# Where a unit of moving weights begins in its place in SBUF: 64 bytes in, or 128

### Which function is being tuned?

```python
h = rms_norm(x, pre_mix_norm[l])
proj = h @ w_in[l]
(hq, hf, hi, hg, mq, mk, mv, dq, dkv, iq, ik, iw, gates) = jnp.split(proj, splits, axis=-1)
...
merged = (g[:, :, 0] * (y_a @ w_branch_a[l])
          + g[:, :, 1] * (y_b @ w_branch_b[l])
          + g[:, :, 2] * (y_c @ w_branch_c[l]))
x = x + rms_norm(merged @ w_out[l], post_mix_norm[l])
h2 = rms_norm(x, pre_ffn_norm[l])
gate, up = jnp.split(h2 @ w_ffn_in[l], 2, axis=-1)
x = x + rms_norm((jax.nn.silu(gate) * up) @ w_ffn_out[l], post_ffn_norm[l])
```

### What does the change do?

Units of the blocks `hi`, `mv`, `hg`, `out0`, `out1`, `fgu`, `down0` and `down1` begin at word 32 of their place (128 bytes) in `raw`, `wh` and `wl`, in place of word 16 (64 bytes). The blocks `lat`, `idx` and `uv`, and all blocks with stationary weights, stay. Instructions, their order, sizes and waits are the same.

```diff
 START, PLACE = 16, 1024 + 64
+
+BEGIN = {n: 32 for n in ("hi", "mv", "hg", "out0", "out1", "fgu", "down0", "down1")}
...
         def halves_of(ring, i, u):
 
             w = UNITS[u][2]
-            if BLOCKS[UNITS[u][0]][0] in APART:
-                return ring[:, i].rearrange("p (k n) -> p k n", k=2)[:, :, 0:w]
-            return ring[:, i, START:START + 2 * w].rearrange("p (k n) -> p k n", k=2)
+            name = BLOCKS[UNITS[u][0]][0]
+            if name in APART:
+                a = BEGIN.get(name, 0)
+                return ring[:, i].rearrange("p (k n) -> p k n", k=2)[:, :, a:a + w]
+            a = BEGIN.get(name, START)
+            return ring[:, i, a:a + 2 * w].rearrange("p (k n) -> p k n", k=2)
 
         def place(ring, i, u):
 
-            if BLOCKS[UNITS[u][0]][0] in APART:
+            name = BLOCKS[UNITS[u][0]][0]
+            if name in APART:
                 return halves_of(ring, i, u)
-            return ring[:, i, START:START + 2 * UNITS[u][2]]
+            a = BEGIN.get(name, START)
+            return ring[:, i, a:a + 2 * UNITS[u][2]]
```

### Where does the old version spend its time?

One profiled execution on the slowest core, in us unless ns is written; L12 is line 12 of the kernel. 1 busy time (PEld: TensorE's weight loads), 2 busy tenths in 40 slices (PEclk: granted clock), 3 DMA queues, 4 the chain that ended last, 5 costly groups with the idle time before them and its releaser, 6 DMA issues.

```text
span 457.8 us, 8894 instructions
## 1 busy us (share of the span) xinstructions
PE 450.4 (98%) x3742; PEld 419.3 (92%) x3742; DVE 312.3 (68%) x416; ACT 246.7 (54%) x359; POOL 57.7 (13%) x76
## 2 busy tenths in 40 slices
PE   8999999999999999999999999999999999999994
PEld 7899998999789999999999888999999999888883
DVE  4676699999638767596559886876565565743532
ACT  6678487338476757544453463854445544443410
POOL 2721012566530100000000000000000000000000
PEclk9999999999999999999999999999999999999999
DMA  7998656544534454669766555655666576756202
GB/s 277 386 326 224 183 178 190 179 137 144 174 103 139 140 183 138 186 191 327 212 190 191 179 179 171 203 185 188 191 208 195 187 194 204 232 198 188 88 0 92
DMA packets 38615, 85.60 MB, mean 187 GB/s; under 512 B 3376, under 2 KB 4912, under 8 KB 38576
## 3 DMA queue, kind: packets, MB, share of 16 engines
q1 hardware_dynamic: 37856, 84.26, 58.3%
q10 hardware_dynamic: 720, 0.79, 0.5%
HBM read 83.79 MB, written 1.25 MB: 186 GB/s over the span
## 4 chain that ended last, share of the span: by engine, by line
PE 96%; DVE 1%; DMA 1%; ACT 1%; SPq 0%; issue 0%; DVEq 0%
PE bank L1485 58%; PE bank L1491 29%; PE bank L1658 1%; PE bank L1517 1%; DMA raw<-w_stream 1%; PE bank L1670 1%; PE bank L1698 1%; PE bank L1645 1%; PE bank L1625 1%; PE bank L1616 1%; DVE wl L861 1%; PE bank L1526 1%; PE bank L1562 0%; PE bank L1567 0%; PE bank L1564 0%; PE bank L1671 0%
## 5 line engine op out<-in xcount | busy, mean ns | idle before, releaser
L861 DVE TENSOR_TENSOR wl<-raw,wh 128x1024 fp32r<-128x1024 f32 (+1 forms) x150 | 186.0, 1270 | 32.0 <-ACT wh L537 31.9
L537 ACT ACTIVATE wh<-raw 128x1024 fp32r<-128x1024 f32 (+1 forms) x150 | 154.7, 1048 | 98.1 <-PE bank L1485 70.5
L1485 PE MATMUL bank<-hTh,wh 128*128 128x256 f32 x672 | 187.7, 279 | 0.0
L1485 PE MATMUL bank<-hTl,wh 128*128 128x256 f32 x672 | 185.7, 276 | 0.0
L1485 PE MATMUL bank<-hTh,wl 128*128 128x256 f32 x672 | 185.7, 276 | 0.0
L1485 PEld LDWEIGHTS bank<-hTh,wh 128*128 128x128 f32 x672 | 126.2, 188 | 1.1 <-issue 0.7
L1485 PEld LDWEIGHTS bank<-hTh,wl 128*128 128x128 f32 x672 | 126.2, 188 | 0.2
L1485 PEld LDWEIGHTS bank<-hTl,wh 128*128 128x128 f32 x672 | 126.1, 188 | 0.0
L1420 POOL TENSOR_TENSOR st<-st 128x1 f32<-128x1 f32 x4 | 2.2, 555 | 282.4 <-DVE st L1324 166.4
L1491 PE MATMUL bank<-wh,hTh 128*128 128x512 f32 (+1 forms) x88 | 34.3, 389 | 0.1
L1491 PE MATMUL bank<-wl,fTh 128*128 128x512 f32 x88 | 34.2, 389 | 0.0
(11 more groups left out here) (229 smaller groups left out, 557.8 us busy)
## 6 DMA issues: line engine op xcount, KB each, us to landing
raw<-w_stream SPq DMA_DIRECT2D x146, 512.0 KB, 4.0
raw<-w_stream SPq DMA_DIRECT2D x4, 328.0 KB, 7.1
x<-x_in SPq DMA_DIRECT2D x4, 256.0 KB, 4.6
raw<-w_stream SPq DMA_DIRECT2D x4, 256.0 KB, 4.7
bias<-bias_scratch SPq DMA_DIRECT2D x8, 128.0 KB, 5.8
x<-x_in SPq DMA_DIRECT2D x1, 1024.0 KB, 6.5
out<-mo SPq DMA_DIRECT2D x3, 256.0 KB, 2.1
post<-post_mix ACTq DMA_DIRECT2D x1, 512.0 KB, 8.3
```

What stands on the lines that cost most here:

```text
L537: did(act.activation(place(wh, u % SPLIT, u), place(raw, u % RING, u), ACT.Copy), high_done, u + 1 - EARLY)
L861: did(dve.tensor_tensor(place(wl, u % RING, u), place(raw, u % RING, u), place(wh, u % SPLIT, u).bitcast(F32), ALU.subtract), low_done, u ...
L1485: ins = pe.matmul(bank[bk][:, i * S:(i + 1) * S], w_[:, k, h * P:(h + 1) * P], x_[:, kt, :], start=first, stop=final, skip_group_check=True)
```

### How fast was the old version?

| | before |
|---|---|
| time, median of 3 (us) | 459.7 (459.38 to 459.72) |
| span of the profiled execution (us) | 457.8 |
| TensorE busy | 98% |
| TensorE weight load busy | 92% |
| VectorE busy | 68% |
| ScalarE busy | 54% |
| share of the chain that ended last: TensorE | 96% |
| granted TensorE clock | 9 (90% or more of full speed) in all 40 slices |

### What happened to the run time?

The kernel needs nearly the same time, 0.20% more.

| | before | after |
|---|---|---|
| time, median of 15 (us) | 459.60 (459.38 to 459.98) | 460.54 (460.12 to 462.25) |
| span of the profiled execution (us) | 457.8 | 458.5 |
| TensorE busy | 98% | 98% |

The ratio of after to before is 1.0020, with a 95% interval of 1.0013 to 1.0028: the change costs 0.9 us.

A forecast was written before the change was run, and what follows sets the result against it. The prediction took TensorE to bound the kernel. 552 matmuls at 6.2 ns more gave 3.4 us, to 463.1 us; the likeliest loss was put lower, at 2.3 us, so 462.0 us, range 457.2 to 465.5.

The forecast's parts named there:

- TensorE bounds the kernel, and only the distance between its matmuls counts.: Whole kernel: TensorE holds 96% of the chain that ended last; the distance between 552 touched matmuls decides the time.
- There is no fixed extra cost per matmul that a better address could take away: Touched matmuls: 226.7 ns for 512 columns and 113.3 ns for 256 are in the ratio of their columns.
- Today moving weights and moving activations begin at the same step within 256 bytes, and the change breaks that.: SBUF addresses: both begin alike if tensors lie back to back; the change shifts only the weights; no size of its own.
- all moving operands share a bad absolute address: Touched matmuls: relieved of it, 552 x 13.4 ns = 7.4 us go, to 452.3 us; faster by over 0.2% had 0.24.
- 64-byte steps change nothing: Reads of moving operands: if only 64-byte steps matter to the reader, no change; within 0.2% had chance 0.30.
- If each touched matmul pays 6.2 ns, as the `idx` units do, the sum is 3.4 us: Touched matmuls: one more fetch each, 552 x 6.2 ns = 3.4 us, to 463.1 us; slower by over 0.2% had 0.46.
- the forecast of a 2.3 us loss: Whole kernel: likeliest loss, put somewhat below 3.4 us because heavy loading may explain part of the 6.2 ns.
- A dearer or cheaper load, rounding or subtraction hides behind TensorE.: Work beside the matmuls: changed times of single accesses there add nothing to the kernel's time.

### Why was the prediction right in its direction and wrong in its size?

The main cause of the measured 0.9 us: with the change the moving weights begin 64 bytes higher than the stationary activations, modulo 256 bytes, where both had begun at the same residue. That lengthens the mean distance between two matmuls with 512 moving columns from 226.7 to 228.9 ns wherever the stream has settled. The 538 steps between touched matmuls took 123.20 us before and 124.08 us after, 0.88 us more; 0.94 us was timed. With the change left in and the stationary activations of the output and down projections moved up by 64 bytes too, those two went back to 226.7 ns, while the one block whose activations had stayed kept 228.8 ns. By what path inside TensorE or SBUF the two begins come to matter to one another was not isolated.

Point by point:

- "TensorE bounds the kernel, and only the distance between its matmuls counts." Right. It held 96% of the chain in both profiles, and in the slower variants too the loss was close to the number of matmuls times their extra distance: with the stationary activations alone moved, 360 x 6.7 ns = 2.4 us against 2.28 us timed.
- "There is no fixed extra cost per matmul that a better address could take away", since 512 and 256 columns stood at 226.7 and 113.3 ns. No address tried gave a mean under 226.7 ns, so nothing contradicts it; that no other address could was not shown.
- "Today moving weights and moving activations begin at the same step within 256 bytes, and the change breaks that." The step was rightly worked out, but the pair was the wrong one. What counts for a matmul is its moving operand against its stationary one; for these matmuls that is the weights against the stationary activations, which stand at the same residue as the moving ones. With the stationary activations of two projections alone moved up by 64 bytes, their matmuls went from 226.7 to 233.3 ns though no moving operand had moved. The rival that all moving operands share a bad absolute address, worth 7.4 us, fell: with everything moved up by 64 bytes the kernel took 459.62 us. So did the rival that 64-byte steps change nothing: each one tried against the stationary operand cost 2.2 ns or more.
- "If each touched matmul pays 6.2 ns, as the `idx` units do, the sum is 3.4 us", and the forecast of a 2.3 us loss taken somewhat below it. This is the step that failed: the term was mis-sized. Measured were 2.2 ns where the stream had settled and 1.6 ns as the mean of all touched matmuls (0.88 us over 538 steps), against 6.2 ns, or 4.2 in the forecast. The 6.2 ns were not a price of addresses. In `idx`, where a tile has 328 columns, the products took 150 ns for the weight tile that begins where all moving weights do and 150 ns for the one 1312 bytes further. The excess of 4.8 ns over 145.2 is thus the same at both begins and goes with something else, such as the 328 columns, which was not tested; the other 1.4 ns came from reading 1.06 us to 0.01 us over only 7 steps. A cost can be carried from one row to another only when the thing it is put down to differs within the row; both tiles were in the stretch and had not been compared. As this was the only row that spoke for a loss, that the direction came out right was partly luck.
- "A dearer or cheaper load, rounding or subtraction hides behind TensorE." Right as far as shown: the distance was 2.2 ns longer also in a stretch of 4.12 us without ScalarE, GpSimd or DMA, and the steps between touched matmuls account for 0.88 of the 0.94 us.

The Trainium skill, SBUF — State Buffer, section "Who interferes with whom", gives TensorE two independent SBUF read ports, one for the moving operand and one for the load of the stationary one. By that the position of the two would be of no account, and the kernel would have stayed at 459.6 us. The runs differ: with the moving weights untouched and the stationary activations alone shifted by 64 bytes, the distance went from 226.7 to 233.3 ns. The measurement decides: in this kernel the time of a matmul depends on where its two operands begin against one another.

The Trainium skill, TensorE: Matmul & The Clock Gate, section "Back-to-back issue gap", gives N / 2.4 + 2.5 ns for an isolated warm matmul, an estimate of 215.8 ns for 512 columns. For a stream of weight loads and matmuls, which is what this kernel runs, the same section gives about 131 ns at 512 columns. No run here reached either: the shortest mean distance was 226.7 ns, at a granted clock of 1.00, the 2.4 GHz level, in the stretch.

### What carries over to other kernels?

When TensorE is the bound with long runs of 512-column fp32r matmuls, look at where moving and stationary operands begin against one another, modulo 256 bytes in the cases tried here, and not at the address of either alone. A shift of 32, 64 or 128 bytes cost 2.2 to 6.7 ns of 226.7 ns per matmul, so an unused tensor in front of one operand can be worth 1 to 3% of such a stretch. To test it, shift the other operand as well and leave one block unshifted as a control in the same execution: the distance between starts over some 50 steps tells 1 ns, where the timed figures need many runs. Leave out the first ten or so steps behind other matmuls, which go up and down for themselves.

### What did the runs show of the hardware that was not expected?

- The cost depends on the begin of the moving weights minus that of the stationary activations, modulo 256 bytes, with its sign: 0 bytes 226.7 ns, +64 228.9, -64 233.3, +128 232.4, +32 233.3 (means over 196 steps in the down projection). No simple rule was found that gives these five.
- -64 bytes gave the same 233.3 ns whichever of the two operands was moved, and in the settled stream the same pattern, steps of about 231 and 236 ns in turn.
- The 228.9 ns of the change is a mean of three unequal steps. Over the down projection, the step behind high by high has a mean of 225.9 ns, the one behind high activations by low weights 229.1 and the one behind low activations by high weights 231.7, where before they had 227.1, 226.5 and 226.6. The profile after shows it in the durations of the three products, which were 389 ns each before:

```profile
L1498 PE MATMUL bank<-wh,fTl 128*128 128x512 f32 x88 | 34.7, 394 | 0.0
L1498 PE MATMUL bank<-wl,fTh 128*128 128x512 f32 x88 | 34.5, 392 | 0.0
L1498 PE MATMUL bank<-wh,fTh 128*128 128x512 f32 x88 | 34.1, 388 | 0.0
```

- The start of a run of 512-column matmuls behind others is uneven, 224 to 236 ns a step after at most one of over 300, before it settles at 226.7 ns. This was so in `mv` in the kernel before, where 9 such steps had a mean of 231 ns. Why is open.
- The products with 256 moving columns stand at 113.3 ns, half of the best 226.7, although their stationary weights begin 64 bytes from the residue of their moving activations, below it for one tile of a unit and above it for the other. So the price is not the same for every width or kind of operand; a change of position for 256 columns alone was not tried, and whether 113.3 ns is their best is open.
- 328 columns took 150 ns, 4.8 ns more than the rate of 512 and 256 columns gives, both at 0 and at +32 bytes against the stationary activations; with 512 columns +32 cost 6.7 ns. The cause is open, and so is whether 328 columns feel the position at all.
